# Delta rule's triangular inverse: one pass over four packed tiles instead of two pair passes through DRAM planes

## The chip, the cores and the metric

One core of a Trainium2 chip. The metric is the time of one execution on the device in microseconds (us). Engines: PE (TensorE), DVE (VectorE), ACT (ScalarE), POOL (GpSimd) and SP, which here only issues DMAs. The four compute engines each follow one common plan in order and wait on semaphores.

## The reference

Two layers; in each, a projection feeds three token mixers (gated linear attention, gated DeltaNet, latent attention), which are gated and merged. 256 context and 256 latent tokens make 512 tokens, D_MODEL 1024. What the change touches is inside the DeltaNet mixer, for 8 heads in 2 directions:

```python
l_strict = where(strict, einsum(k_beta, k) * decay, 0)
t_inv = triangular_solve(eye + l_strict, eye, lower=True, unit_diagonal=True)
u = t_inv @ v_beta
w = t_inv @ (k_beta * exp(g_cum))
att = where(incl, einsum(q, k) * decay, 0)
# scan over chunks: v_new = u - w s;  o = q_dec s + att v_new;  s = s*d + k_end^T v_new
```

## The kernel before

The kernel works in fp32 with token tiles of 128 (4 tiles, `tt`), and takes the two DeltaNet directions and two heads together: 4 systems (`u`) of 128 x 128 for a tile, 4 head pairs (`g`) in each of 2 layers (`l`), so 8 **rounds** (l,g). `schedule()` lists about 2550 items; `weave` merges lists by relative position. Each engine's block walks the list, so its order fixes the order on PE, ACT, DVE and POOL, and SP's DMAs as well (weight loads at the last use of the slot that they replace, scratch DMAs at their own items).

A round is made of these items:

- `dproj(l,g)`: projections `dqkv` of the pair (6 columns j of 8 matmuls in 4 pieces), ACT copy, five convolution taps on DVE (`cv`, line 1940), SiLU in ACT and DVE steps (`dsilu`, `dsil2`), and for q and k the norm: ACT square (`dnq`, line 1601), PE sum and ACT ln and exp (`dn`, PE waits for line 1601), DVE multiply (line 1964). The last two of its six steps have no projection matmuls of their own.
- `head(l,g)`, for each tile: `d1` (PE broadcasts the decays, DVE line 1972, ACT exp line 1610), `d2` (PE k k^T and q k^T; DVE writes the decayed matrices bLT, 512 columns, line 1983, and bATT, line 1986), `dt` (DVE transposes 256 columns, line 1994; SP stores the four 128 x 128 matrices to DRAM, lines 920 and 921). Then `db`: SP loads the 64 diagonal blocks of 32 x 32 in their rows from DRAM to 64 partitions (line 930) and beta (line 931). Then `sol`: POOL inverts the 64 blocks by forward substitution in 31 steps (lines 996 to 1004), and stores the blocks (line 1014) into zeroed 128 x 128 planes of XD.
- `invert(l,g)`, for two tile pairs p one after the other: `xl`, SP loads the planes of two tiles (lines 947 and 948) into 256 columns of O for each tile and into bXT; the second pair's load waits until the first pair's `dx6` has read O. `dv` transposes on DVE (lines 2008 and 2009). Then, tile by tile: `dx` (PE, 8 matmuls of 32 x 32, DVE copy line 2015), `dya` (8 matmuls, 4 DVE ops of 32 x 64, line 2021), `dyb` (8 matmuls, 4 ACT ops of 32 x 64, line 1626), `dx6` (4 matmuls of 64 x 64, ACT copy line 1619), `dy6` (4 matmuls, 2 ACT ops, lines 1632 and 1634). These put the blocks together to the inverse of 128.
- `d3`, for each tile: transposes of k and v on PE; ACT copies (line 1616), then DVE writes bKE (line 2002). DVE's part waits for ACT's.
- `scan(l,g,n)`, four steps: `sk`, `sq`, `st` (ACT copies to bVN, line 1637), `su` (PE waits for that copy; DVE line 2055), `sa`.

`gdn()` orders them: for g = 0 `weave(qk, zy)`, then invert with `d3`; for g = 1, 2 the second half of the next pair's q and k projections is woven with invert; then `head(l, g+1)` with a quarter of the round's share of merge work (`gate` and `ys` pieces, 4 matmul records each), then the scan with the v projections and the rest of that share. For g = 3 half of its share is woven with invert. So `sol(l, g+1)` has the scan of round g, and what follows until `dx(l, g+1)`, as its cover.

## Time and profile before

| | |
|---|---|
| median of 3 runs | 2557.88 us (2553.23 to 2560.52) |
| the profiled execution: its own time | 2558.39 us |
| its span, first to last instruction | 2556.6 us |
| mean granted TensorE clock | 0.935 of 2.4 GHz |
| busy: PE, weight loads, DVE, ACT, POOL | 2249.1, 1511.6, 957.2, 808.4, 351.3 us |
| bytes moved by DMA | 203.84 MB, mean 80 GB/s |

The busy time of PE is the union of its matmul records; when PE waits, the granted clock soon falls to 0.5 (1.2 GHz) and the matmuls after the wait take twice as long, so a stretch can show a busy PE that is slow. DeltaNet's rounds lie between 348 and 868 us in layer 0 and between 1750 and 2184 us in layer 1.

### The profile page before, as it was taken

What the parts mean: (1) busy time and instruction counts of PE and PEld (TensorE: products, weight loads), DVE (VectorE), ACT (ScalarE), POOL (GpSimd) and SP (SyncE); (2) the same over time, 40 slices, a digit from 0 to 9 for tenths busy, and PEclk for the clock granted to TensorE, in tenths of its full rate; (3) what the DMA queues carried; (4) which work ended last, traced back from release to release, by engine and by line L of the source; (5) the groups of instructions that cost most, each with busy time, mean ns of one, the idle gap of its engine ahead of it and who ended that gap; (6) DMA issues with size and microseconds to landing.
All of it is one profiled execution on the core that took longest, in us unless ns stands there. A gap on an engine that the chain in (4) does not pass through costs nothing. (4 is left out here: it accounts for less than half of the span.)

```text
span 2556.6 us, 32145 instructions
## 1 busy us (share of the span) xinstructions
PE 2249.1 (88%) x11226; PEld 1511.6 (59%) x11226; DVE 957.2 (37%) x2389; ACT 808.4 (32%) x2165; POOL 351.3 (14%) x568
## 2 busy tenths in 40 slices
PE   6998987798987978999999999988687886889998
PEld 3675555555554666555674447756465564766687
DVE  1023354554554324333331111246555563233321
ACT  2223333333433123444321122334323332235421
POOL 1000005052423000000000000001460532000000
PEclk8999989798988999999999999999797988999999
DMA  8215321121212112111222242113221312223233
GB/s 286 80 33 165 101 71 60 48 62 46 88 37 71 42 58 68 42 50 43 68 66 82 104 148 69 49 34 103 71 74 55 104 53 58 80 68 101 93 122 132
DMA packets 224735, 203.84 MB, mean 80 GB/s; under 512 B 29999, under 2 KB 220035, under 8 KB 224067
## 3 DMA queue, kind: packets, MB, share of 16 engines
q1 hardware_dynamic: 220608, 187.93, 23.9%
q0 software_dynamic: 2400, 13.52, 1.5%
q8 instruction: 95, 1.56, 0.3%
q10 hardware_dynamic: 1571, 0.34, 0.1%
q14 instruction: 61, 0.50, 0.1%
HBM read 184.91 MB, written 16.85 MB: 79 GB/s over the span
## 5 line engine op out<-in xcount | busy, mean ns | idle before, releaser
L1035 PE MATMUL bank<-hT,ring 128*128 128x512 f32 (+2 forms) x1856 | 727.3, 540 | 13.9 <-ACT WORK L1579 8.1
L1035 PEld LDWEIGHTS bank<-hT,ring 128*128 128x128 f32 (+1 forms) x1856 | 338.3, 192 | 280.4 <-issue 245.0
L1035 PE MATMUL bank<-ring,hT 128*128 128x256 f32 (+2 forms) x2112 | 465.2, 376 | 39.2 <-DVE O L1790 19.8
L1035 PEld LDWEIGHTS bank<-ring,hT 128*128 128x128 f32 x2112 | 389.2, 194 | 115.4 <-issue 37.0
L1035 PE MATMUL bank<-WORK 128*128 128x128 f32 (+5 forms) x2160 | 375.0, 324 | 43.0 <-issue 16.3
L1035 PEld LDWEIGHTS bank<-WORK 128*128 128x128 f32 (+2 forms) x2160 | 300.8, 196 | 144.9 <-issue 118.3
L1035 PE MATMUL bank<-yT,ring 128*128 128x512 f32 (+1 forms) x768 | 276.8, 494 | 0.0
L1035 PEld LDWEIGHTS bank<-yT,ring 128*128 128x128 f32 x768 | 139.2, 193 | 80.4 <-issue 71.5
L1004 POOL TENSOR_TENSOR WORK<-WORK 64x31 f32<-64x31 f32 (+15 forms) x248 | 150.3, 606 | 19.4
L1002 POOL TENSOR_TENSOR WORK<-WORK 64x31 f32<-64x31 f32 (+15 forms) x248 | 146.4, 590 | 19.5
L1940 DVE SCALAR_TENSOR_TENSOR WORK<-WORK,CW 128x512 f32<-128x512 f32 (+1 forms) x192 | 145.8, 760 | 3.2
L1384 ACT ACTIVATE E<-bank 128x512 f32<-128x512 f32 (+1 forms) x84 | 44.9, 535 | 298.2 <-PE bank L1035 297.8
L1023 POOL DMA_DIRECT2D yT<-xs x2 | 1.1, 564 | 902.8 <-PE bank L1035 902.8
L1035 PE MATMUL bank<-ring,WORK 128*128 128x512 f32 (+1 forms) x272 | 108.2, 536 | 0.0
L1038 PE MATMUL bank<-K,WORK 128*128 128x128 f32 (+1 forms) x506 | 89.1, 295 | 18.7 <-issue 9.9
L1038 PEld LDWEIGHTS bank<-K,WORK 128*128 128x128 f32 (+1 forms) x506 | 65.8, 150 | 58.9 <-issue 41.7
L1035 PE MATMUL bank<-O,WORK 32*32 32x32 f32 (+1 forms) x768 | 31.7, 241 | 73.3 <-DVE O L2009 69.5
L996 POOL TENSOR_TENSOR WORK<-WORK 64x1024 f32<-64x1024 f32 x8 | 15.2, 1904 | 583.2 <-DMA WORK<-BD 583.2
L1396 ACT ACTIVATE WORK<-bank 128x128 f32<-128x128 f32 (+3 forms) x182 | 47.1, 271 | 151.4 <-PE bank L1035 151.4
L1035 PE MATMUL bank<-MT,ring 128*128 128x512 f32 (+1 forms) x256 | 83.8, 486 | 2.7 <-DVE MT L1824 2.7
L1035 PEld LDWEIGHTS bank<-O,WORK 32*32 32x32 f32 (+1 forms) x768 | 23.6, 144 | 94.3 <-issue 89.0
L1579 ACT ACTIVATE WORK<-bank 128x512 f32<-128x512 f32 (+1 forms) x48 | 26.9, 560 | 162.7 <-PE bank L1035 162.7
(195 smaller groups left out, 2219.7 us busy)
## 6 DMA issues: line engine op xcount, KB each, us to landing
ring<-in_w_in_dram SPq DMA_DIRECT2D x92, 1024.0 KB, 5.4
ring<-in_ada_w_dram SPq DMA_DIRECT2D x24, 1024.0 KB, 6.0
ring<-in_w_branch_dram SPq DMA_DIRECT2D x24, 1024.0 KB, 5.0
LD<-WORK SPq DMA_DIRECT2D x64, 128.0 KB, 1.9
ring<-in_w_out_dram SPq DMA_DIRECT2D x8, 1024.0 KB, 5.0
ring<-in_mla_q_up_dram SPq DMA_DIRECT2D x8, 576.0 KB, 4.6
xs<-yT POOLq DMA_DIRECT2D x2, 2048.0 KB, 11.1
O<-XD SPq DMA_DIRECT2D x32, 128.0 KB, 2.5
```

The lines of the kernel that those rows point to most:

```text
L996: pool.tensor_tensor(a, a, bc(SLB[rows, :], 2, [q, BASE, BASE]), ALU.mult)
L1002: link(pool, "pool", pool.tensor_tensor(t, a[:, j + 1:BASE, j:j + 1].broadcast_to([q, m, w]), y[:, j:j + 1, 0:w].broadcast_to([q, m, w]), ...
L1004: ins = pool.tensor_tensor(y[:, j + 1:BASE, 0:w], y[:, j + 1:BASE, 0:w], t, ALU.subtract)
L1023: pool.dma_start(yT[:, :, :], xs[l]).then_inc(s_back, 16)
L1035: return nc.tensor.matmul(o, a, b, start=start, stop=stop, skip_group_check=True)
L1038: return nc.tensor.transpose(o, a, ident)
L1384: link(act, "act", nc.scalar.activation(dst, src, ACT.Abs))
L1396: ins = nc.scalar.activation(MT2[:, c0:c0 + w], ps[:, c0:c0 + w], ACT.Square, accum_out=mS[:, at + i:at + i + 1])
L1579: ins = nc.scalar.activation(PAD[:, 2 * pj + a0:2 * pj + 2, 2:258], ps[:, a0 * LC:T].rearrange("p (s n) -> p s n", n=LC), ACT.Copy)
L1940: ins = V_.scalar_tensor_tensor(acc, src, wv, acc, ALU.mult, ALU.add)
```

## The change

- **Packed triangles.** The forward direction's matrix is strictly triangular on one side and the backward one's on the other, so their sum in one 128 x 256 area (LTP) holds both. It is held twice, for even and odd g. `d2` now writes bATT first, then the decayed matrix in place in DC (512 columns), then the sum (256 columns), each waiting for the one before (`ln`).
- **Only diagonal blocks through DRAM.** A new step `dd` copies the diagonal blocks on ACT, 4 ops of 32 partitions x 128 elements a tile; `dt` transposes 64 columns instead of 256; the stores hold 32 KB a tile and direction pair instead of 128 KB. DRAM holds the 64 systems one after the other. `db` and `xl` are gone: POOL itself loads the blocks and beta, solves, stores, and loads the inverse blocks to LAND (128 partitions x 16 pieces of 128 B). The zeroed planes of XD and the two DMAs that zero them are gone.
- **One pass.** `invert` is `dv, dw, dx, dya, dyb, dx6, dy6`, each once for four tiles. `dv` makes 4 transposes of 128 columns (and for g = 0 a memset of XN, in O, after branch A's `yT`); `dw` is new: 12 ACT ops of 32 partitions x 256 elements that place the blocks; `dya` has 16 matmuls for four tiles instead of 32 and 2 DVE ops instead of 16; `dx6`'s copy (128 x 512) and half of `dy6`'s (64 x 512) move from ACT to DVE.
- **Order.** For g = 2, `head(l, 3)` comes ahead of `invert(l, 2)`: all of the q and k projections, then the head with 3 items of merge work, then invert with `d3` and 4 more; the early share is a half of 14 items instead of a quarter.
- **New waits.** The staging areas share space with bVN, which `st` writes: ACT's `st(l,g,0)` waits for the stores of round g+1 to land (of round 3 at most). `dt` and `d1` no longer wait for the copy PX; `dw` waits for the scan before and `dv`.

```diff
-PLANE = P * P + P
-TILE_D = 4 * PLANE
-BLOCK_D = BASE * P + BASE
+BLOCK_D = BASE * BASE
+SYSTEMS = 4 * 4 * NBLK
...
-        t = [[(k, l, g, tt) for k in ("d1", "d2", "dt")] for tt in range(TT)]
-        return weave(t[0], t[1]) + weave(t[2], t[3]) + [("db", l, g), ("sol", l, g)]
+        t = [[(k, l, g, tt) for k in ("d1", "d2", "dd", "dt")] for tt in range(TT)]
+        return weave(t[0], t[1]) + weave(t[2], t[3]) + [("sol", l, g)]
 
...
+        return [(k, l, g) for k in ("dv", "dw", "dx", "dya", "dyb", "dx6", "dy6")]
...
-            early = mine[:len(mine) // (2 if g == 3 else 4)]
+            early = mine[:len(mine) // (4 if g < 2 else 2)]
...
             if g == 0:
-                out += weave(qk, zy) + weave(invert(l, g), kv)
-            elif g < 3:
-                out += qk[:len(qk) // 2] + weave(qk[len(qk) // 2:], weave(invert(l, g), kv))
+                out += weave(qk, zy) + weave(invert(l, g), kv) + weave(head(l, 1), early)
+            elif g == 1:
+                out += qk[:len(qk) // 2] + weave(qk[len(qk) // 2:], weave(invert(l, g), kv)) + weave(head(l, 2), early)
+            elif g == 2:
+                n = len(early) // 2
+                out += qk + weave(head(l, 3), early[:n]) + weave(invert(l, g), kv, early[n:])
             else:
                 out += weave(early, weave(invert(l, g), kv))
-            if g < 3:
-                out += weave(head(l, g + 1), early)
...
+        LTP = area(1, 2 * TT * 256).rearrange("p (g s n) -> p g s n", g=2, s=TT)
...
+        STG = area(1, TT * P).rearrange("p (s n) -> p s n", s=TT)
+        STGT = bVN[:, 256:512].rearrange("p (s n) -> p s n", s=TT)
+        LAND = area(1, TT * P).rearrange("p (s n) -> p s n", s=TT)
+        LANDT = O[:, :, D - P:D]
+        XN = O[:, :, D - 2 * P:D - P]
+        PXA = bVN[:, 0:256].rearrange("p (s n) -> p s n", s=TT)
+        PXB = bS.rearrange("p (s n) -> p s n", s=TT)
...
+                    for r, src in ((0, STGT[:, tt, :]), (1, STG[:, tt, 2 * BASE:4 * BASE])):
+                        at = (4 * tt + 2 * r) * NBLK * BLOCK_D
+                        sp.dma_start(LD[0, at:at + 2 * NBLK * BLOCK_D].rearrange("(u p j) -> p u j", u=2, j=BASE),
+                                     src.rearrange("p (u j) -> p u j", u=2)).then_inc(s_lout, 16)
...
+                    pool.wait_ge(s_lout, 16 * 2 * TT * (n + 1))
+                    pool.wait_ge(s_beta, 128 * (l + 1))
+                    if n:
+                        pool.wait_ge(*done(("sol", (n - 1) // 4, (n - 1) % 4), "pool"))
+                    pool.dma_start(SLA[rows, :], systems(LD)).then_inc(s_lblk, 16)
+                    pool.dma_start(SLB[rows, :], BD[l, g].rearrange("t u (b i) -> (t u b) i", i=BASE)).then_inc(s_lblk, 16)
...
-                    if n == 0:
-                        pool.wait_ge(s_xzero, 32)
-                    else:
-                        for p in range(2):
-                            pool.wait_ge(s_xin[p], 64 * n)
-                    pool.dma_start(blocks(XD), y).then_inc(s_xout, 16)
+                    if n:
+                        pool.wait_ge(s_land, 16 * n)
+                    pool.dma_start(systems(XD), SLY[rows, :]).then_inc(s_xout, 16)
+                    pool.wait_ge(s_xout, 16 * (n + 1))
+                    if g:
+                        pool.wait_ge(*done(("dv", l, g - 1), "dve"))
+                        pool.wait_ge(*done(("dw", l, g - 1), "act"))
+                        pool.wait_ge(*done(("dyb", l, g - 1), "pe"))
+                    pool.dma_start(LAND[:, :, :].rearrange("p s (u c) -> p (s u) c", c=BASE),
+                                   XD[0, :].rearrange("(v p c) -> p v c", p=P, c=BASE)).then_inc(s_land, 16)
...
+                    for tt in range(TT):
+                        for p in range(NBLK // 2):
+                            for u in range(4):
+                                bj, bi = block_pairs(u)[p]
+                                c0, lt = tt * 2 * BASE + u % 2 * BASE, LTP[blk(bj), g % 2, tt, u % 2 * P:(u % 2 + 1) * P]
+                                ins = mm(ps[blk(bi), c0:c0 + BASE], lt[:, blk(bi)], x_plain(tt, u)[blk(bj), :])
...
+                elif k == "dya":
+                    _, l, g = it
+                    pe.wait_ge(*done(("dx", l, g), "dve"))
+                    for tt in range(TT):
                         for u in range(4):
...
+                            bj, bi = block_pairs(u)[u // 2]
+                            c0, h = tt * 2 * BASE + u % 2 * BASE, head_cols(u % 2)
+                            ins = mm(ps[blk(bi), c0:c0 + BASE], x_turned(tt, u)[blk(bi), :], PXA[blk(bi), tt, h])
...
+                elif k == "dd":
+                    _, l, g, tt = it
+                    act.wait_ge(*done(("d2", l, g, tt), "dve"))
+                    act.wait_ge(s_lout, 16 * 2 * TT * rounds(l, g))
+                    lt = DC[:, tt % 2, :].rearrange("p (u n) -> p u n", u=4)
+                    for b in range(NBLK):
+                        ins = nc.scalar.activation(STG[blk(b), tt, :].rearrange("p (u n) -> p u n", u=4),
+                                                   lt[blk(b), :, blk(b)], ACT.Copy)
+                elif k == "dw":
+                    _, l, g = it
+                    act.wait_ge(*done(("dv", l, g), "dve"))
+                    act.wait_ge(s_zero, 4 * l + 4)
+                    if g:
+                        scan_left(act, l, g - 1, NB - 1, "pe")
+                        act.wait_ge(*done(("dx6", l, g - 1), "pe"))
+                    for b in range(NBLK):
+                        half = slice(0, 2 * BASE) if b < 2 else slice(2 * BASE, 4 * BASE)
+                        nc.scalar.activation(two_heads(XN)[blk(b), :, :, blk(b % 2)],
+                                             two_heads((LAND if b < 2 else LANDT)[:, :, half])[blk(b)], ACT.Copy)
+                    for b in range(NBLK):
+                        for r in range(2):
+                            half = slice(2 * r * BASE, (2 * r + 2) * BASE)
+                            ins = nc.scalar.activation(two_heads(bXT[:, :, r * 256:(r + 1) * 256])[blk(b), :, :, blk(b)],
+                                                       two_heads((LAND if r else LANDT)[:, :, half])[blk(b)], ACT.Copy)
                 elif k == "dyb":
-                    _, l, g, tt = it
...
+                    _, l, g, n = it
+                    if n == 0:
+                        act.wait_ge(s_lout, 16 * 2 * TT * (rounds(l, min(g + 1, 3)) + 1))
...
-                    dec = DC[:, tt % 2, :].rearrange("p (r n) -> p r n", r=2)
-                    ins = V_.tensor_tensor(bLT[:, tt, :].rearrange("p (r n) -> p r n", r=2),
-                                           bc(ps[:, 0:256], 1, [P, 2, 256]), dec, ALU.mult)
+                    dec = DC[:, tt % 2, :]
+                    two_r = dec.rearrange("p (r n) -> p r n", r=2)
                     if tt in tiles(l):
-                        ins = V_.tensor_tensor(bATT[:, g % 2, tt, :].rearrange("p (r n) -> p r n", r=2),
-                                               bc(ps[:, 256:512], 1, [P, 2, 256]), dec, ALU.mult)
+                        ln(V_.tensor_tensor(bATT[:, g % 2, tt, :].rearrange("p (r n) -> p r n", r=2),
+                                            bc(ps[:, 256:512], 1, [P, 2, 256]), two_r, ALU.mult))
+                    ln(V_.tensor_tensor(two_r, bc(ps[:, 0:256], 1, [P, 2, 256]), two_r, ALU.mult))
+                    ins = V_.tensor_tensor(LTP[:, g % 2, tt, :], dec[:, 0:256], dec[:, 256:512], ALU.add)
                 elif k == "dt":
                     _, l, g, tt = it
...
+                    dve.wait_ge(*done(("dd", l, g, tt), "act"))
+                    dve.wait_ge(s_lout, 16 * 2 * TT * rounds(l, g))
+                    if g >= 2:
+                        scan_left(dve, l, g - 2, NB - 1, "pe")
+                    ins = V_.transpose(STGT[:, tt, :], STG[:, tt, 0:2 * BASE])
...
+                elif k == "dx6":
+                    ins = V_.tensor_copy(PXB, ps[:, :].rearrange("p (s n) -> p s n", s=TT))
+                elif k == "dy6":
+                    _, l, g = it
+                    dve.wait_ge(*done(("dw", l, g), "act"))
+                    ins = V_.tensor_scalar(two_heads(bXT[:, :, 256:512])[CH:P, :, :, 0:CH],
+                                           ps[CH:P, :].rearrange("p (s h n) -> p s h n", s=TT, h=2), -1.0, None, ALU.mult)
```

## Rows read from the trace of the kernel before

**Rows 1.** The page's part on busy time

```profile
PE 2249.1 (88%) x11226; PEld 1511.6 (59%) x11226; DVE 957.2 (37%) x2389; ACT 808.4 (32%) x2165; POOL 351.3 (14%) x568
```

**Rows 2.** The waits of the whole span: engine line waited for, us, times, longest

```profile
POOL WORK L996 <- DMA WORK<-BD: 583.2, 8, 108.6
...
PE bank L1035 <- DVE O L2009: 69.5, 23, 17.3
```

**Rows 3.** Stretches: length, PE, PEld, DVE, ACT, POOL busy, clock, DMA share, GB/s

```profile
462.00:483.00 21.00, 12.20 (x269) 9.61 (x268) 10.55 (x38) 7.48 (x30) 0.00 (x0) 0.50 0.18 52
690.00:724.00 34.00, 21.14 (x291) 11.72 (x289) 20.87 (x54) 18.03 (x48) 0.00 (x0) 0.74 0.16 48
...
1830.00:1849.00 19.00, 11.78 (x266) 9.41 (x266) 10.28 (x37) 7.90 (x31) 0.00 (x0) 0.59 0.10 30
...
2118.00:2136.00 18.00, 0.71 (x17) 0.68 (x18) 1.63 (x5) 1.08 (x3) 7.50 (x17) 0.64 0.29 74
```

**Rows 4.** PE in order of time: start, us, instruction, [idle before, releaser]

```profile
466.30 0.46 PE L1035 MATMUL bank<-O,WORK 32*32 32x32 f32 x16 [3.92 <-DVE O L2009]
...
708.22 0.46 PE L1035 MATMUL bank<-O,WORK 32*32 32x32 f32 x16 [5.31 <-DVE O L2009]
...
799.09 0.46 PE L1035 MATMUL bank<-O,WORK 32*32 32x32 f32 x16 [11.80 <-DVE O L2009]
...
2135.29 0.47 PE L1035 MATMUL bank<-O,WORK 32*32 32x32 f32 x16 [17.33 <-DVE O L2009]
```

**Rows 5.** From head (0,3) to dx(0,3), several engines; last, head (1,3)'s end

```profile
732.83 1.61 PE L1035 MATMUL bank<-WORK 128*128 128x128 f32 x13
...
736.54 0.76 DVE L1994 STREAM_TRANSPOSE WORK<-WORK 128x256 f32<-128x256 f32 x2
...
745.70 1.91 POOL L996 TENSOR_TENSOR WORK<-WORK 64x1024 f32<-64x1024 f32 x1 [75.56 <-DMA WORK<-BD]
...
789.91 0.24 POOL L1004 TENSOR_TENSOR WORK<-WORK 64x31 f32<-64x31 f32 x1
790.45 1.12 POOL L1014 DMA_DIRECT2D XD<-WORK  x1 [0.30 <-POOL WORK L1004]
...
798.17 0.45 DVE L2008 STREAM_TRANSPOSE WORK<-O 128x256 f32<-128x256 f32 x1 [13.05 <-DMA WORK<-XD]
...
2069.09 1.95 PE L1035 MATMUL bank<-WORK 128*128 128x128 f32 x16
```

**Rows 6.** Groups by form: count, busy us, mean ns, idle before

```profile
L1983 DVE TENSOR_TENSOR WORK<-bank,SQ 128x512 f32<-128x512 f32 x32 | 21.7, 685 | 3.4 <-PE bank L1035 3.2 <-ACT SQ L1610 0.2
...
L2021 DVE TENSOR_SCALAR O<-bank 32x64 f32<-32x64 f32 x128 | 28.1, 220 | 14.1 <-PE bank L1035 12.2
...
L2008 DVE STREAM_TRANSPOSE WORK<-O 128x256 f32<-128x256 f32 x32 | 13.7, 428 | 55.6 <-DMA WORK<-XD 55.5
...
L1616 ACT ACTIVATE WORK<-bank 128x256 f32<-128x256 f32 x32 | 12.1, 378 | 8.6 <-PE bank L1038 8.4
```

**Rows 7.** PE at the end of dproj(1,1), as in rows 4

```profile
1805.69 0.59 PE L1035 MATMUL bank<-hT,ring 128*128 128x512 f32 x1
...
1818.12 2.05 PE L1035 MATMUL bank<-RS,ONES 128*128 128x512 f32 x2 [10.79 <-ACT RS L1601]
...
1827.36 1.19 PE L1035 MATMUL bank<-RS,ONES 128*128 128x512 f32 x1 [4.64 <-ACT RS L1601]
```

**Rows 8.** ACT and PE at scan (0,2)'s first step

```profile
738.80 0.60 ACT L1637 ACTIVATE WORK<-bank 128x512 f32<-128x512 f32 x1 [3.32 <-PE bank L1035]
...
738.60 3.60 PE L1035 MATMUL bank<-hT,ring 128*128 128x512 f32 x8
742.04 1.05 PE L1035 MATMUL bank<-WORK 128*128 128x128 f32 x8
```

**Rows 9.** DMA issues: KB each, median us to landing

```profile
LD<-WORK SPq DMA_DIRECT2D x64, 128.0 KB, 1.9
...
XD<-WORK POOLq DMA_DIRECT2D x8, 256.0 KB, 4.1
```

More of the change, by code:

```diff
@@ L216, in head @@
     def head(l, g):
-        t = [[(k, l, g, tt) for k in ("d1", "d2", "dt")] for tt in range(TT)]
-        return weave(t[0], t[1]) + weave(t[2], t[3]) + [("db", l, g), ("sol", l, g)]
+        t = [[(k, l, g, tt) for k in ("d1", "d2", "dd", "dt")] for tt in range(TT)]
+        return weave(t[0], t[1]) + weave(t[2], t[3]) + [("sol", l, g)]
     def invert(l, g):
-        out = []
-        for p in range(2):
-            one, two = ([(k, l, g, 2 * p + i) for k in ("dv", "dx", "dya", "dyb", "dx6", "dy6")] for i in range(2))
-            out += [("xl", l, g, p)] + weave(one, two)
-        return out
+        return [(k, l, g) for k in ("dv", "dw", "dx", "dya", "dyb", "dx6", "dy6")]
     def scan(l, g, n):
@@ L854, in hybrid_block @@
         zg_index = {i: n for n, i in enumerate(zg)}
-        def plan_prev_tile(it):
-            before_it = kinds[it[0]][:nth(it, "order") - 1]
-            same = [i for i in before_it if i[3] % 2 == it[3] % 2]
-            return same[-1] if same else None
         def plan_prev(it, ks):
@@ L2034, in _ @@
                     if g == 3:
-                        for i in range(2):
-                            dve.wait_ge(*done(("dx6", l, g, 2 + i), "pe"))
+                        dve.wait_ge(*done(("dx6", l, g), "pe"))
+                        dve.wait_ge(*done(("dw", l, g), "act"))
                     for tt in tiles(l):
@@ L2064, in _ @@
                     if g == 3:
-                        for i in range(2):
-                            dve.wait_ge(*done(("dx6", l, g, 2 + i), "pe"))
+                        dve.wait_ge(*done(("dx6", l, g), "pe"))
+                        dve.wait_ge(*done(("dw", l, g), "act"))
                     if n:
```

237 lines of the change are left out of this document (84 added, 153 removed), and 2 rows, old and new, of the table PHASE.

## The prediction

> **What bounds the kernel now.** I read the page's busy times first: PE is busy 2249.1 of 2556.6 us [rows 1], so 307 us at most can come from waits, and some more from matmuls that run at the lower clock. The view of waits then shows which waits the change can reach: PE waits 69.5 us in front of `dx` for the DVE transposes of the loaded planes, more than for any other step of the DeltaNet part; POOL's 583.2 us in front of the solve cost nothing by themselves, since POOL has nothing else to do [rows 2]. The timeline of PE splits the 69.5 us. In rounds 1 and 2 of a layer the second pair's `dx` waits for its own load (5.31 us in round (0,2), the other three are like it); in round 0 both pairs wait (3.92 us before the first); in round 3 PE waits for the solve itself: 11.80 us in layer 0 and 17.33 us in layer 1 [rows 4]. The stretches show the lower clock: round (0,0)'s inversion runs wholly at 0.50, that of (0,2) at 0.74 with PE busy 21.14 of 34 us [rows 3]. So what bounds it is PE nearly everywhere, and chains of short steps around each inversion.
>
> **Part 1, one pass in round 0.** Before, PE stands idle from 462.38 us (466.30 less 3.92) and the next head starts at the end of the stretch, 483.3: 20.9 us; in layer 1 the same stretch takes 19.2 [rows 3, 4]. After, no load follows `yT`. The chain: memset and four transposes of 128 columns at a little over half of the 428 ns for 256 [rows 6], 1.7 us; `dx` for four tiles 1.6; DVE copy 0.6; `dya`, with the ACT work of `dw` in front of it. `dw` is 12 ops of 256 elements; the nearest row is 378 ns for 256 columns on all partitions [rows 6], so 4.2 us on ACT. DVE's part of `d3` waits for ACT's copy, which is queued behind `dw`, and DVE's `dya` behind that; this puts the end of `dya` at 8.0 us. Then `dx6` 1.8, its copy 0.8, `dy6` 1.9: 12.6 us. Saved: 8.3 and, with DVE's backlog in layer 1, 5.8. Here `dya`'s 16 DVE ops of 220 ns become 2, which I take at 0.38 each.
>
> **Part 2, one pass in round 1.** The 5.3 us load wait goes, and about 3 us of DVE ops; but DVE and ACT still carry the last projections' convolution, SiLU and norm, so the end of `dproj` ends last. I take 5 us in each layer; the bounds are 0 (that chain alone rules) and 12.9, all of PE's idle time in such a stretch (34 less 21.14) [rows 3].
>
> **Part 3, the head becomes longer.** DVE now waits between the parts of `d2`. A 512-column op takes 0.685 us by itself [rows 6] against a pitch of 0.60 back to back; two of them with their waits 1.5, the sum 0.36: 1.86 us a tile instead of 1.2, +2.6 for four. The transposes save 0.6. `dt` waits for ACT's `dd` (four ops, 1.1 us), which stalls DVE 1.2 us in each tile pair, +2.4. DVE ended 2.9 us behind PE (737.30 against 734.44) [rows 5]; now 7.3. PE doesn't wait in the head, but two things stand behind it. In rounds 0 and 1 ACT's `st` copy waits for the last store: DVE's end at +7.8 us from PE's end, issue and landing 2.5 (1.9 in [rows 9]), so 744.8 us on the clock of round (0,2), and 745.4 with the copy. PE wants it at 742.04, and its two pieces of cover, 3.60 us, are already counted [rows 8]. It stalls 3.5 us, with everything behind that copy on ACT's queue: four rounds, +14. The ends are 0, if stores land while PE is late anyhow, and 6.
>
> **Part 4, round 2's new order.** The last two steps of `dproj` have no matmuls; before, the inversion stood beside them. In layer 1's round 0 that end is seen almost bare: from the end of the last projection, 1806.28 us, to the last `dn`, 1827.36, 21.1 us with waits of 10.79 and 4.64 [rows 7]; there DVE had other work too. The steps' own durations add up to 14. I take 16, nearer to the sum as DVE has nothing else. The stretch of 34 us from 690 then takes 24: the last projection ends 4 us sooner without the inversion's matmuls between its pieces (695.9), +16, +2 for `dn`. That is -10. Then head 3; then invert with `d3` (about 10 us of PE) and four merge pieces of 1.8 each (3.60 for two) [rows 8]: 17.5, and 5 of PE idle until DVE, 7.3 us late, has done `dv`. The scan loses those pieces (-7.5) and some cover (+1.5). Layer 0: +6.5. In layer 1 pieces are half as long: -10 +15 +5 -3.8 +2.5 = +8.7.
>
> **Part 5, round 3's wait for the solve.** From head 3's end on PE to `dx` it was 799.09 - 734.44 = 64.65 us, and 2135.29 - 2071.04 = 64.25 in layer 1 [rows 4, 5]. This need grows by 3.8: +4.4 for DVE; the solve's start after the stores I leave as it is (SP's two loads become POOL's); from the solve's end, 790.15, to `dx` it was 8.9 [rows 5], with the store now in 64 pieces of 4 KB and the load in 2048 of 128 B, for which the nearest row is the store that scatters in such pieces, 4.1 [rows 9]; I take 2.5 for the store, 4.1 for the load and 1.7 for waking and transposes, 8.3 in all, so -0.6. PE's work in between was 52.9 (64.65 less 11.80) and 46.9; part 4 adds 16.5 (17.5 + 5 - 7.5 + 1.5) and 18.7. That makes 69.4 against 68.45: no stall in layer 0, 11.8 saved; 65.6 against 68.05 in layer 1: 2.45 left, 14.9 saved, and 1.85 of the second pair's load. The stretch of 18 us around layer 1's wait shows PE busy 0.71 and the clock at 0.64 [rows 3]; matmuls after such waits run at 1.2 GHz. Less waiting there gives about 3 us in each layer, -6.
>
> **At nothing:** the memset of bXT (POOL idle over 100 us before the first solve), the zeroing DMAs, the 16 matmuls fewer in a round (inside parts 1 and 4), SP's queue, which no longer stands in front of the planes' loads; weight loads wait for PE's slots, not for these.
>
> **Sum.** Round 0: -14.1; round 1: -10; `st`: +14; round 2: +15.2; round 3: -28.55; clock: -6. Together -29.45 us, against the profiled execution's own 2558.39 us: **2529 us**. The median of the runs is 0.5 us lower, which is nothing here.
>
> POOL's DMAs: the eight that POOL issues inside rounds land in 4.1 us while DVE works beside them [rows 9]. The Trainium skill, page SBUF — State Buffer, section "SBUF: two separate sides" (the box on DVE blocking DMA), says that POOL's descriptors can't be written while DVE runs an op that takes both ports, and gives 3.1 us instead of 0.62 for one such DMA; by that rule the three transfers in line on the solve's path would be some 7 us late and the sum about -15 instead of -29 (an estimate from the page's figures).
>
> **Rivals.**
> - *Larger gain, 2495.* The one pass takes the DVE chain short enough that all 69.5 us before `dx` go, and the `st` wait is covered. For it: DVE is busy only 20.87 of 34 us in such a stretch [rows 3]. Against it: ACT gets `dw` and `dd`, 4.2 us more in a round. 2558 - 69.5, given back 6 of new waits.
> - *No change, 2556.* Round 2's bare end takes the measured 21.1 instead of 16 in both layers and loses the clock, PE's stall in round 3 stays at 5, and round 1 gains nothing: +10 +8 +10 = 28.
> - *POOL's DMAs late, 2540.* Each of load, store, load takes 4.1 us and more; it decides where a solve ends last, (0,3), (1,3) and (1,1): three times 4.
> - *Slower, 2575.* Place: ACT's `st(l,g,0)` in rounds 0 and 1 and DVE's late end of the head. If DVE ends 12 us behind PE instead of 7.3, `su` stalls 8 us in four rounds (+18 over the forecast), `dv` of round 2 5 more in each layer (+10), and the need of the solve grows by as much in six (+19, as the spare of 1 us in round 3 is used up at once). It decides from about 9 us of lateness on. For it: DVE is busy 10.55 of 21 us even in the lightest stretch, and ops wait for one another; against it: nothing in the rows is that slow.
> - *The solve isn't moved in effect*, if round 3's head still waited for round 2: it reads areas held twice, so only DC and bVN could hold it. Part of the case without change.
>
> **How the numbers follow.** Forecast 0.47 (2515 to 2545 by itself), larger gain 0.16, POOL's DMAs 0.08, no change 0.14, slower 0.15. A measurement can tell about 0.3% from no change, 8 us. Faster: 0.47 + 0.16 + 0.08 and little of the fourth, 0.71; same 0.13; slower 0.16. The range leaves out the ends of the second and the last: 2498 to 2568.
>
> **What would show it.** In the new profile: `dx` has one wait a round, and in round 3 at most 3 us; PE waits 3 to 4 us for line `st` on ACT in rounds (l,0) and (l,1); a wait of over 10 us in front of `dn` at the end of round 2's projections; head 3's solve starts before invert 2's `dx`; DVE's groups of `dya` shrink from 28 us to 6. The forecast is wrong if `dx` still waits over 8 us in round 3, if `su` waits over 6 us, or if round 2's end takes over 21 us.

## The result, and the profile after

Median 2521.97 us (2517.47 to 2524.89, 4 runs) against 2555.62 us for the kernel before in the same session: ratio 0.9865, 95% interval 0.9848 to 0.9882. That is 1.35% faster and clear of noise, 7 us below the forecast of 2529 and inside its range. The profiled execution took 2524.81 us (span 2523.0), 33.6 us less than that of before; the mean granted clock is 0.941 where it was 0.935.

The page's busy times of the changed kernel (to set beside [rows 1]):

```profile
PE 2224.9 (88%) x10970; PEld 1497.6 (59%) x10970; DVE 942.9 (37%) x2271; ACT 849.4 (34%) x2205; POOL 365.7 (14%) x591
```

Of the 33.6 us, 24.2 are PE busy time and only 9.4 are idle time. Put down to the plan's items, 17.7 of the 24.2 are the records of `dx` to `dy6`: they keep PE busy for 44.7 us where it was 62.4. Only 3.5 of these come with the matmuls that the change drops (the 16 of `dya` a round, 256 records in all, since each matmul leaves two); the other 14.2 are the same matmuls of 32 x 32 and 64 x 64, issued for four tiles in a row instead of tile by tile. The last 6.5 us are spread over all other items, from -2.7 to +2.2 us each. What became of the waits shows in the view of waits, PE only: us in all, times, longest. First the kernel before:

```profile
PE bank L1035 <- ACT RS L1601: 34.2, 15, 10.8
...
PE bank L1035 <- DVE O L1790: 19.8, 8, 3.9
```

Then the changed kernel:

```profile
PE bank L1004 <- ACT RS L1575: 70.0, 17, 10.0
...
PE bank L1004 <- DVE O L2005: 25.5, 5, 6.9
PE bank L1004 <- DVE O L1784: 24.8, 8, 8.4
```

The wait in front of `dx` fell from 69.5 us [rows 2] to 25.5 (line 2005 is the transpose of the loaded blocks). In front of `dn`, the norm that ends the next pair's projections, it rose from 34.2 to 70.0: the wait moved one step up the plan and most of it stayed. The wait for branch A's gate work (`z2`, line 1790 before, 1784 now) rose by 5.0 us.

PE in order of time, the rows that answer to [rows 4] (start, length, and in brackets the idle time before; `dx` of rounds (0,0), (0,2), (1,0), (1,2), (1,3)), with the two `dn` of round 2's projections in front of the second:

```profile
469.46 0.23 PE L1004 MATMUL bank<-WORK 32*32 32x32 f32 x1 [1.91 <-DVE O L2005]
...
694.58 2.05 PE L1004 MATMUL bank<-RS,ONES 128*128 128x512 f32 x2 [5.79 <-ACT RS L1575]
702.77 2.04 PE L1004 MATMUL bank<-RS,ONES 128*128 128x512 f32 x2 [6.15 <-ACT RS L1575]
...
724.72 0.23 PE L1004 MATMUL bank<-WORK 32*32 32x32 f32 x1 [5.36 <-DVE O L2005]
...
1814.97 0.23 PE L1004 MATMUL bank<-WORK 32*32 32x32 f32 x1 [5.57 <-DVE O L2005]
...
2044.09 0.23 PE L1004 MATMUL bank<-WORK 32*32 32x32 f32 x1 [6.89 <-DVE O L2005]
...
2105.57 0.23 PE L1004 MATMUL bank<-WORK 32*32 32x32 f32 x1 [5.82 <-DVE O L2005]
```

Round 3's wait for the solve went from 11.80 us to nothing in layer 0 (`dx` follows other matmuls at 787.69 us) and from 17.33 to 5.82 in layer 1.

Groups by form, to set beside [rows 6]:

```profile
L1597 ACT ACTIVATE WORK<-SQ 32x128 f32<-32x128 f32 x128 | 39.3, 307 | 22.3 <-DVE WORK L1976 21.0
...
L1976 DVE TENSOR_TENSOR WORK<-SQ 128x256 f32<-128x256 f32 x32 | 13.6, 425 | 1.1
L1613 ACT ACTIVATE WORK<-O 32x256 f32<-32x256 f32 x32 | 13.2, 414 | 0.4
...
L1983 DVE STREAM_TRANSPOSE WORK<-WORK 128x64 f32<-128x64 f32 x32 | 7.5, 239 | 14.5 <-ACT WORK L1597 14.3
...
L2010 DVE TENSOR_SCALAR O<-bank 32x256 f32<-32x256 f32 x16 | 6.7, 420 | 0.6 <-PE bank L1004 0.3
```

`dya` on DVE (line 2010) shrank from 28.1 us to 6.7; ACT got `dd` (39.3 us, line 1597) and `dw` (12 ops of about 0.41, 4.9 us a round; lines 1608 and 1613). The sum of 256 columns (line 1976) takes 0.43, not 0.36.

By PE's clock time at the same plan item in both traces, the difference after less before runs as follows; each column is the change inside the stretch.

| stretch | forecast | layer 0 | layer 1 |
|---|---|---|---|
| head 0 to the end of the next projections | 0 | +6.6 | -1.2 |
| inversion of round 0 (part 1) | -8.3, -5.8 | -7.9 | -1.9 |
| head 1 and scan 0 (`st`) | +3.5 | +0.1 | +1.7 |
| inversion of round 1, with projections (part 2) | -5 | -5.0 | -6.0 |
| head 2 and scan 1 (`st`) | +3.5 | +0.4 | +1.0 |
| round 2 (part 4) | +6.5, +8.7 | +4.2 | +5.0 |
| round 3 (part 5, and 3 us of clock in each layer) | -14.8, -19.75 | -16.0 | -14.2 |

What lies before, between and after these stretches makes -0.4 us in all (-1.4, -0.7, +1.7). A single profile has noise of its own: head (0,0) starts between 346.1 and 354.3 us in the profiles of the changed kernel and the eleven kernels below, though their plans are the same up to there.

### The profile page after: what moved, and what is told of

It reads as the page before. It is cut to its first block and busy times, and to the rows that moved or that the text cites. A ratio compares the mean times of both kernels' runs of the same rounds, so it can differ in the third digit from the quotient of the medians.

```text
span 2523.0 us, 31417 instructions
## 1 busy us (share of the span) xinstructions
PE 2224.9 (88%) x10970; PEld 1497.6 (59%) x10970; DVE 942.9 (37%) x2271; ACT 849.4 (34%) x2205; POOL 365.7 (14%) x591
## 5 line engine op out<-in xcount | busy, mean ns | idle before, releaser
L1004 PE MATMUL bank<-WORK 128*128 128x128 f32 (+4 forms) x3056 | 408.3, 295 | 75.6 <-DVE O L2005 25.5
L1004 PEld LDWEIGHTS bank<-WORK 128*128 128x128 f32 (+3 forms) x3056 | 328.7, 177 | 189.4 <-issue 149.8
L1004 PE MATMUL bank<-RS,ONES 128*128 128x512 f32 (+1 forms) x64 | 42.0, 746 | 70.0 <-ACT RS L1575 70.0
L1004 PEld LDWEIGHTS bank<-ring,WORK 128*128 128x128 f32 x272 | 51.5, 190 | 39.7 <-issue 23.0
```

Of the source, the lines that this page charges most:

```text
L1004: return nc.tensor.matmul(o, a, b, start=start, stop=stop, skip_group_check=True)
```

## The experiments

Every time is a median, and every ratio is to runs of the kernel before in the same session; the changed kernel itself is at 2521.97 us, ratio 0.9865. The kernel before had medians of 2554.36 to 2561.21 us in the five sessions, so a difference between two kernels of different sessions is known only to some 5 us.

**Round 2 in its old order.**

```diff
-            early = mine[:len(mine) // (4 if g < 2 else 2)]
+            early = mine[:len(mine) // (4 if g < 3 else 2)]
...
-            elif g == 1:
-                out += qk[:len(qk) // 2] + weave(qk[len(qk) // 2:], weave(invert(l, g), kv)) + weave(head(l, 2), early)
-            elif g == 2:
-                n = len(early) // 2
-                out += qk + weave(head(l, 3), early[:n]) + weave(invert(l, g), kv, early[n:])
+            elif g < 3:
+                out += qk[:len(qk) // 2] + weave(qk[len(qk) // 2:], weave(invert(l, g), kv)) + weave(head(l, g + 1), early)
```

> The changed kernel with round 2 in the order of round 1 again (head 3 behind the inversion of round 2, a quarter of its merge pieces ahead of the scan). By the prediction's terms the new order is worth round 3's 28.55 us and 6 us of clock, less round 2's 15.2: 19 us, so 19 us slower than the changed kernel (about 2541), and PE waits 10 us and more in front of round 3's dx. The rival: the stretches of rounds 2 and 3 moved by -11.8 and -9.2 us in the changed kernel, and rounds with one pass in the old order, (0,1) and (1,1), moved by -5.0 and -6.0 on their own; with the same in round 2 and a second pair's load gone in round 3, the order would be worth 3 to 8 us only (2525 to 2530). If it is worth nothing: 2522.

2536.85 us (2534.79 to 2538.49), ratio 0.9923 (0.9908 to 0.9939): the order is worth 15 us, nearer to the forecast's 19 than to the 3 to 8 of the rival. Three waits come back, in the timeline of PE (the first `su` of round (0,2), `dx` of (0,3) and of (1,3)):

```profile
739.44 1.96 PE L1001 MATMUL bank<-WORK 128*128 128x128 f32 x8 [4.58 <-issue]
...
797.75 0.23 PE L1001 MATMUL bank<-WORK 32*32 32x32 f32 x1 [7.94 <-DVE O L2002]
...
2119.58 0.23 PE L1001 MATMUL bank<-WORK 32*32 32x32 f32 x1 [11.71 <-DVE O L2002]
```

The first is the `st` wait in round 2, of the size that the forecast had given to rounds 0 and 1 (4.4 us in layer 1's round 2). So the new order saves 8 us of solve wait in layer 0 and 6 in layer 1, and also 9 us of waits for stores in the two rounds 2, which I had not booked as its merit. Set stretch beside stretch, round 3 is 9.3 and 5.2 us shorter with the new order and round 2, in spite of the 9 us, 1.7 us longer in each layer: 11.2 us for the two rounds of both layers. Of the 13.7 us between the two profiled executions 3.7 lie ahead of head (0,0), where the plan is the same, so 15 may be a few us too much. My rival compared stretches of two rounds that had different waits to lose.

**No wait for the stores in rounds 0 and 1.**

```diff
-        STGT = bVN[:, 256:512].rearrange("p (s n) -> p s n", s=TT)
+        def STGT(g):
+            return (bVN[:, 256:512] if g in (0, 3) else VT[:, 1, 256:512]).rearrange("p (s n) -> p s n", s=TT)
...
-    act.wait_ge(s_lout, 16 * 2 * TT * (rounds(l, min(g + 1, 3)) + 1))
+    act.wait_ge(s_lout, 16 * 2 * TT * (rounds(l, 3 if g == 2 else g) + 1))
...
+                        if g < 3:
+                            dve.wait_ge(s_lout, 16 * 2 * TT * (rounds(l, g) + 1))
...
```

(The last wait is new: DVE's last step of the v projections writes VT and waits for the stores instead.)

> The changed kernel with the transposed diagonal blocks of heads 1 and 2 staged in VT, which is free then, instead of bVN, so that ACT's first st copy of rounds 0 and 1 no longer waits for the last stores to land. By the prediction's term (3.5 us in each of four rounds) it is 14 us faster (about 2508). The rival, from the changed kernel's trace: PE's waits in front of the first su are 0.50, 0.50, 1.32 and 1.42 us, so 3.7 us faster at most (2518). If ACT has no work behind it that PE wants and the wait is covered: no change.

2517.46 us (2513.95 to 2518.81), ratio 0.9843 (0.9826 to 0.9861). That is 4.5 us, near to what the four short waits in the trace add up to (3.7), and not 14; the intervals of this kernel and the changed one touch, so the waits gone from the trace (0.50, 0.50, 1.32, 1.42 us) carry this more than the medians do.

**DVE's `dt` behind the next pair's steps.**

```diff
-        t = [[(k, l, g, tt) for k in ("d1", "d2", "dd", "dt")] for tt in range(TT)]
-        return weave(t[0], t[1]) + weave(t[2], t[3]) + [("sol", l, g)]
+        t = [[(k, l, g, tt) for k in ("d1", "d2", "dd")] for tt in range(TT)]
+        dt = [("dt", l, g, tt) for tt in range(TT)]
+        return weave(t[0], t[1]) + weave(t[2], t[3]) [:4] + dt[:2] + weave(t[2], t[3])[4:] + dt[2:] + [("sol", l, g)]
...
+                    if tt >= 2:
+                        dve.wait_ge(*done(("dd", l, g, tt - 2), "act"))
```

> The changed kernel with the DVE transposes dt of each tile pair moved behind the next pair's first steps, so that DVE doesn't wait for ACT's dd (14.3 us of DVE waits in the whole kernel, 1.8 us a round). If the head's late DVE end is what costs the 6.6 us that the changed kernel loses in head (0,0) and what makes dx of round 2 late, it gives 1.8 us there and 1 to 2 us in front of dx of rounds (0,2), (1,0), (1,2) and (1,3): 5 to 8 us faster (2514 to 2517). The rival: DVE's own added work, the three steps of d2, sets its end, and the waits for dd lie where other work is missing anyway: within 2 us of the changed kernel.

2522.26 us (2521.18 to 2523.49), ratio 0.9867: no change in all. Behind head (0,0) the PE wait even grew, and another cause ends it; the timeline of PE there:

```profile
376.59 3.56 PE L1005 MATMUL bank<-ring,hT 128*128 128x256 f32 x8 [9.62 <-DMA ring<-in_w_in_dram]
```

SP stores a pair's blocks when `dt` is done and issues the next weights behind that; with `dt` later, the weights went out at 371.0 us instead of 363.8, and the stores' median landing in that window rose from 1.7 to 4.7 us because six of the eight then stood behind two loads of 1 MB. But the sum hides two effects. DVE did end its heads sooner (4.3 us behind PE in heads (0,1) and (0,2), where it was 5.4), and the stretch from head (0,0) to the end of the next projections is 3.1 us shorter. The later stores cost as much: PE's waits in front of the first `su` of rounds 0 and 1 are 1.41, 1.10, 2.19 and 2.29 us instead of 0.50, 0.50, 1.32 and 1.42. So the rival's number came out, but not its reason; what the waits for `dd` cost without the later stores was not tried.

**Two passes over one load.**

```diff
-        return [(k, l, g) for k in ("dv", "dw", "dx", "dya", "dyb", "dx6", "dy6")]
+        return [("dv", l, g), ("dw", l, g)] + [(k, l, g, p) for p in range(2) for k in ("dx", "dya", "dyb", "dx6", "dy6")]
...
-                    for tt in range(TT):
+                    for tt in (2 * q, 2 * q + 1):
```

> The changed kernel with its one load, one set of turned blocks and one dw, but with dx to dy6 run for tiles 0 and 1 and then for tiles 2 and 3. Part 1 has the chain from dx to dy6 at 12.6 less 1.7 us for memset and transposes; run a second time, without ACT's 4.2 us of dw in it, it costs 5 to 7 us in each round 0 (10 to 14), and in the other six rounds, where other work stands beside it, 1 to 2 each: 16 to 26 us slower (2538 to 2548). The rival: the gain came from the loads that are no longer waited for, and the second pass hides beside the first: round 0 loses 2 us in each layer and the others nothing, 4 us slower (2526).

2562.54 us (2561.07 to 2569.91), ratio 1.0029 (1.0019 to 1.0040): 40 us slower than with one pass, more than either theory said, and slower than the kernel before. The view of waits has a new group, and the timeline of round (0,2) shows where it comes from (line 2008 is the copy of `dx`'s result, 1991 is `d3` on DVE, 1590 `d3`'s copy on ACT, 1608 and 1613 are `dw`):

```profile
PE bank L1004 <- DVE WORK L2008: 38.7, 8, 5.4
```

```profile
736.21 0.40 ACT L1613 ACTIVATE WORK<-WORK 32x256 f32<-32x256 f32 x1
...
738.40 0.40 ACT L1613 ACTIVATE WORK<-WORK 32x256 f32<-32x256 f32 x1
738.82 0.38 ACT L1590 ACTIVATE WORK<-bank 128x256 f32<-128x256 f32 x1
739.29 0.76 DVE L1991 TENSOR_TENSOR WORK<-bank,WORK 128x256 f32<-128x256 f32 x2 [5.14 <-issue]
739.96 0.28 DVE L2008 COPY WORK<-bank 128x128 f32<-128x128 f32 x1
...
740.39 0.23 PE L1004 MATMUL bank<-WORK,O 32*32 32x32 f32 x1 [5.41 <-DVE WORK L2008]
```

With twelve items instead of seven to weave with `d3`, the first `d3` had slipped behind `dw`. ACT's copy then waited out `dw`, DVE's part of `d3` waited for the copy, and `dx`'s copy, already computed on PE, waited behind it. So this run changed two things. The next takes them apart.

**The same, with the first `d3` ahead of `dw`.**

```diff
+        for g in range(4):
+            i, j = out.index(("dw", l, g)), out.index(("d3", l, g, 0))
+            if i < j:
+                out[i], out[j] = out[j], out[i]
```

> The kernel with two passes again, but with the first tile's d3 ahead of dw, as the changed kernel has it. In the two-pass kernel before, d3 stood behind dw, and PE waited 5.4 us in front of the first dya in nearly every round: ACT's copy of d3 stood behind the 4.9 us of dw, DVE's d3 behind that, and DVE's copy of dx behind DVE's d3. If that order was the larger part of its 40 us, this kernel is 8 times 4 to 5 us faster than it (2523 to 2530), and one pass by itself is worth 1 to 8 us. If the second chain is what costs (my reading of part 1, 5 to 7 us in a round and more than I gave it outside of round 0), the order is worth 0 to 10 us and the time is 2552 to 2562. Between them, 2538 to 2546, both count.

2539.74 us (2536.89 to 2541.44), ratio 0.9938 (0.9924 to 0.9953). Both count: the place of one item is worth 23 us over eight rounds, the second pass 18 us. Measured from `dx` to the end of `dy6` it costs 4.4, 4.6, 2.4 and 3.5 us in layer 0's rounds and 3.8, 2.4, 4.2 and 2.4 in layer 1's, so about 4 in a round 0, not the 5 to 7 I gave it, and 2.4 to 4.6 in the others, not 1 to 2. They add up to 27.7 us, of which 10 come back elsewhere; 3 of the 10 lie between head (0,0) and the next projections' end, where the plan is the same in both kernels, and why is left open.

**Merge pieces into the bare end of the projections.** From here on the kernels are made from the one without the `st` wait.

```diff
-        share, at = (1, 1, 1, 2), 0
+        share, at = (3, 4, 4, 5), 0
...
-            early = mine[:len(mine) // (4 if g < 2 else 2)]
+            nt = (0, 5 + 2 * l, 6 + l, 0)[g]
+            tail, mine = mine[:nt], mine[nt:]
+            early = mine[:(3, 3, 7, 13)[g]]
...
+            if tail:
+                n = (nt + 1) // 2
+                put(out, ("dn", l, g + 1, 2), tail[:n])
+                put(out, ("dn", l, g + 1, 3), tail[n:])
```

(`put` inserts a list in front of an item.)

> The kernel without the st wait (2517.5 us), with 5 to 7 merge pieces of the scans of rounds 1 and 2 and of round 3 put in front of the last two dn of the projections woven with rounds 1 and 2, where PE waits 6.3, 4.9, 5.8 and 6.2 us in layer 0 and as long in layer 1. If these waits are PE's idle time to be had, pieces of 1.9 us (layer 0) and 0.95 us (layer 1) fill up to 11 us a round in layer 0 and 6 in layer 1, and what the scans lose of cover gives back a third: 15 to 25 us faster than the kernel it is made from (2493 to 2502). The rival: the scans' chains of short steps and the solves want the same pieces as cover, so the waits only move there: within 4 us (2514 to 2521).

2492.79 us (2489.54 to 2494.87), ratio 0.9755 (0.9740 to 0.9769): 25 us less than its parent by the medians, 22 by the two ratios, from the order alone; between the two profiled executions DeltaNet's rounds differ by 25.3. PE's waits for `dn`, 70.0 us in the changed kernel:

```profile
PE bank L1017 <- ACT RS L1588: 44.4, 19, 10.6
```

**v pieces there instead.** The merge shares stay as they were.

```diff
+            if g in (1, 2) or (g == 0 and l):
+                vp = pieces(("dqkv", l, g + 1, 4)) + pieces(("dqkv", l, g + 1, 5))[:2]
+                put(out, ("dn", l, g + 1, 2), vp[:3])
+                put(out, ("dn", l, g + 1, 3), vp[3:])
+                vs = [i for i in vs if i not in vp]
```

> The kernel without the st wait (2517.5 us), with six of the eight pieces of the v projections (1.88 us each in both layers) put in front of the last two dn of the next round's projections, for rounds 1 and 2 and layer 1's round 0, in place of standing in the scan behind. PE's waits there, 11 to 15 us in each of five places, are filled. If the scans keep enough cover with their merge pieces, about 50 us of waits go and up to half comes back: 25 us faster (about 2492). The rival as above: the scan of 16 or 12 short steps loses 11 us of cover and waits for DVE and ACT instead: within 4 us, or slower in layer 1, where the merge pieces are only 0.95 us long.

2504.22 us (2502.74 to 2505.05), ratio 0.9802: 13 us, half of the hoped gain. Beside the merge-in-tail kernel it loses 9 us in layer 0's rounds, with a new wait of 5.80 us in front of `dx(0,3)`. In layer 1 it gains 16 us from head (1,0) to the end of scan (1,2) and gives 16 back behind it:

```profile
2082.61 0.23 PE L1016 MATMUL bank<-WORK 32*32 32x32 f32 x1 [18.49 <-DVE O L2021]
```

From head (1,3)'s end on PE to that `dx` it is 71.2 us, against 70.5 in the changed kernel and 67.4 in the merge-in-tail kernel: the work taken out of this interval only uncovered the solve.

**The new order for all rounds, or for rounds 1 and 2.** Merge pieces in the tail as above (with shares of 14, 18, 17 and 23), all heads after the first ahead of the inversion before them.

```diff
...
+            if g < 3:
+                out += weave(qk, zy if g == 0 else [])
+                out += weave(head(l, g + 1), early[:3]) + weave(invert(l, g), kv, early[3:])
...
```

> The merge-in-tail kernel (2492.8 us) with the order that the change gives to round 2 given to rounds 0 and 1 as well: projections, next head, inversion, scan; and six v pieces in front of the last two dn in layer 1's round 0. Heads 1 to 3 then all stage in bVN, and no st copy waits. In layer 1 the distance from a head's end on PE to its dx was 68 to 71 us in every round of the last two kernels, whatever stood between, so the solve bounds these rounds. If so, a head that is 25 to 30 us earlier takes these waits (3 to 12 us in front of dn or dx in rounds (1,0), (1,1), (1,2)): 8 to 15 us faster (2478 to 2485). The rival: the inversion no longer stands beside the projections of rounds 0 and 1, so each of these stretches loses 10 to 15 us of PE's cover, as round 2's did (+4 and +5 us), in four rounds: 2500 to 2510.

> The same, with round 0 left in its old order. Rounds 1 and 2 have the new one. If the solve bounds layer 1's round (1,1) only from head (1,1), which is not moved here, the gain is half of that of the kernel before: 4 to 8 us (2485 to 2489). If lost cover decides, 2496 to 2502, between the merge-in-tail kernel and the all-forward one.

2496.10 us (2487.99 to 2500.51), ratio 0.9763, and 2503.11 us (2500.68 to 2505.70), ratio 0.9791: neither beats the merge-in-tail kernel, and the second is slower than both it and the all-forward one, which neither of its theories had (up to 2502). Its profiled execution reached head (0,0) 5 us after the all-forward kernel's, where the plans are the same, so part of its distance is not the order's. The stretches differ by layer: layer 0's rounds got 9 us longer than the merge-in-tail kernel's with the new order in both kernels, layer 1's got 8 us shorter when all rounds had it and stayed the same with rounds 1 and 2 alone (both kernels also have the six v pieces in layer 1's round 0, so these 8 us are not the order's alone). Every round of the new order shows one new wait for DVE after the head, as rounds (0,1) and (1,1) of the all-forward kernel:

```profile
604.24 0.23 PE L1016 MATMUL bank<-WORK 32*32 32x32 f32 x1 [4.74 <-DVE O L2017]
...
1917.14 0.23 PE L1016 MATMUL bank<-WORK 32*32 32x32 f32 x1 [6.18 <-DVE O L2017]
```

**Each layer with its own order, and then cover for `dx`.** The second kernel adds, between the next head and `dx`:

```diff
...
+                if l == 0:
+                    inv = weave(invert(l, g), kv, early[6:])
+                    put(inv, ("dx", l, g), early[3:6])
+                else:
+                    inv = weave(invert(l, g), kv, early[3:])
+                    put(inv, ("dx", l, g), vp[:3])
+                    vp = vp[3:]
+                out += inv
...
```

> Layer 0 as in the merge-in-tail kernel, layer 1 as in the all-forward kernel. From the end of layer 0's DeltaNet part to that of layer 1 they took 1283.5 us (834.5 to 2118.1) and 1276.9 us (842.3 to 2119.2), and to its end layer 0 took 8 us less in the first. If the two layers' parts add up, 2492.8 less 6 to 9 us: 2484 to 2487. The rival: the all-forward kernel's gain in layer 1 stood on a later start of weights or of DVE's queue there, and doesn't come here: 2493.

> The kernel before, with three pieces between the next head and dx (merge pieces of 1.9 us in round (0,2), v pieces of 1.88 us in layer 1's rounds 0 to 2, where the two left of round 0 are two), where PE waits 6.0 to 6.4 us for DVE, which ends the head that much behind PE. If that wait is DVE's lateness, as part 3 of the prediction has it (7.3 us), the pieces hide 4 to 5.6 us in each of four rounds, less a third given back in the scans: 10 to 16 us faster than the kernel before (2470 to 2475). The rival: layer 1's rounds are bound by the time from a head to its dx, so there only the pieces' place changes: layer 0's 4 us alone (2481).

2483.03 us (2482.18 to 2483.91), ratio 0.9695 (0.9678 to 0.9712), and 2471.82 us (2470.03 to 2473.61), ratio 0.9652 (0.9637 to 0.9667). The first is 1 us beyond the range of its first theory, 10 us from its rival; the second is inside the range of its first. The last one is 2% faster than the changed kernel with the same matmuls; its page and waits:

```profile
PE 2212.1 (90%) x10970; PEld 1491.3 (60%) x10970; DVE 943.9 (38%) x2271; ACT 849.2 (34%) x2205; POOL 367.9 (15%) x591
```

```profile
PE bank L1043 <- ACT RS L1614: 31.8, 17, 4.9
...
PE bank L1043 <- DVE O L2048: 19.6, 6, 10.3
```

PE's waits in front of `dx` fell from 6.02, 5.86, 6.19 and 6.37 us to 2.59, 2.43, 1.10 and 1.30 in the four rounds with pieces there. In round (1,3), behind the scan that gave up its v pieces, it rose from 3.04 to 10.25 us.

## Why the prediction was right, and where it was not

The sum, 29.45 us, was 4.1 short of the 33.6 measured, and the forecast's mechanism decided: one pass where the second load was waited for, and round 3's head, and with it the solve, taken ahead. But the small error of the sum is made of larger ones that cancel, and that they cancel is luck: `st` cost 11 us less than forecast and round 2 six less, while the stretches from head 0 cost 5 more and layer 1's rounds 0 and 3 gained 9 less. Below, "-7.9 for -8.3" is measured for forecast.

- **Part 1, layer 0:** -7.9 for -8.3. DVE's transposes, `dw` beside `dx` and one wait of 1.44 us in front of `dx6` are there as worked out. **Layer 1:** -1.9 for -5.8. The step that failed is taking the same chain with only "DVE's backlog" off: there `dx` waits 5.57 us, and it waits for the solve, as the end of that chain shows (POOL, then DVE, in order of time):

```profile
1806.40 0.57 POOL L976 DMA_DIRECT2D XD<-WORK  x1 [0.29 <-POOL WORK L969]
1809.55 1.23 POOL L982 DMA_DIRECT2D WORK<-XD  x1 [2.58 <-DMA XD<-WORK]
...
1813.93 0.89 DVE L2005 STREAM_TRANSPOSE O<-WORK 128x128 f32<-128x128 f32 x4 [2.67 <-DMA WORK<-XD]
```

But half of this miss doesn't recur where the plan of this stretch is the same: in the kernels with the old order for round 2, without the `st` wait and with merge pieces in the tail, the wait is 2.75 or 2.76 us, and the stretch 5.4 us shorter than before; the stretch ahead of it is 0.3 us longer than before there, instead of 1.2 shorter. The first of them:

```profile
1825.18 0.23 PE L1001 MATMUL bank<-WORK 32*32 32x32 f32 x1 [2.75 <-DVE O L2002]
```

- **Part 2:** -5.0 and -6.0 for -5 each. The wait did go to the end of `dproj`: PE waits 1.5, 6.3 and 4.9 us in front of the last three `dn` that stand beside round (0,1)'s inversion, where it was nothing, 0.8 and 2.2.
- **Part 3, the head:** the step that failed is "two things stand behind it": there is a third. DVE's added time, 4.4 us for the forecast, was 5.5 and 5.0 in the heads 3 and 2.9 to 3.9 in heads 1 and 2. But in head (0,0) branch A's gate work (`z`, line 1784) is behind it on DVE and PE's next projections wait for that: 8.45 us where it was 3.86, and 6.6 us lost by the end of the stretch. The row of 16 records at 397.09 us makes 1.7 more of it: 5.41 us at a granted clock of 0.72, 3.72 before (at 393.93 us) at 1.00. The timelines of DVE show the last `z2` op at 368.64 before and at 371.90 after, although the head began 1.4 us sooner.

```profile
368.64 0.69 DVE L1790 TENSOR_TENSOR O<-O,E 128x512 f32<-128x512 f32 x1
```

```profile
370.57 0.69 DVE L1774 TENSOR_TENSOR E<-E,bank 128x512 f32<-128x512 f32 x1 [1.69 <-ACT E L1529]
...
371.90 0.69 DVE L1784 TENSOR_TENSOR O<-O,E 128x512 f32<-128x512 f32 x1
```

- **Part 3, `st`:** +14 was 3.2 by stretches and 4.5 by experiment. ACT did wait, 2.46 us each time (the copy at 498.97 us on ACT's own timeline), but it cost PE only 0.50, 0.50, 1.32 and 1.42 us. Two things were smaller than I took them: `dt` ended 5.4 us behind PE in layer 0 and 6.2 or 6.3 in layer 1 instead of 7.8, and from there to ACT's copy it was 2.2 us instead of 2.5. Together that is 2.7 of the 3.0 us that are missing in layer 0. The term of 3.5 was a difference of two estimated times, multiplied by four. In the old order's round 2 the same wait is 4.58 us.

```profile
498.97 0.60 ACT L1631 ACTIVATE WORK<-bank 128x512 f32<-128x512 f32 x1 [2.46 <-DMA LD<-WORK]
```

- **Part 4:** +4.2 and +5.0 for +6.5 and +8.7. The last projection ended 695.9 us on the old clock, as predicted, and the stretch from head 3's end to the inversion's took 22.5 us, as predicted (17.5 and 5; PE waits 5.36). The bare end took 16.0 us with `dn` in both layers, where I had 18. Layer 1's scan got 5.5 us shorter, where I had 1.3: losing the four merge pieces did not uncover its short steps further.
- **Part 5:** layer 0 lost all 11.80 us of wait, and layer 1 11.5 instead of 14.9: the need from head to `dx` became 70.5 us, not 68.05. DVE's end is 5.0 us later behind PE's instead of 4.4. From the end of the solve to `dx`, which I took as 0.6 us less than before, it is 1.6 us more, and most of that is the last load: it landed after 6.2 us, where the other seven rounds took 4.2 to 4.4, and SP had issued a weight load of 1 MB 0.8 us ahead of it.

```profile
2097.40 0.37 SPq L895 DMA_DIRECT2D ring<-in_w_in_dram  x1
...
2098.21 1.21 POOL L982 DMA_DIRECT2D WORK<-XD  x1 [2.58 <-DMA XD<-WORK]
...
2104.54 0.89 DVE L2005 STREAM_TRANSPOSE O<-WORK 128x128 f32<-128x128 f32 x4 [8.97 <-DMA WORK<-XD]
```

  What I left out is that one pass shortens round 3 as well. From `dx` to the end of `dy6` the stretch shrank by 8.6 us in layer 0, of which 3.4 are merge pieces that moved in front of `dx`; the second-pass experiment prices that pass alone at 2.4 to 3.5. The 6 us for the clock are not seen as a term of their own; outside `dx` to `dy6` PE's busy time fell by 6.5 us in all, so a term of about this size fits but isn't shown.
- **The order as a whole:** parts 4, 5 and the clock made 19 us; undoing it gave 15. The 15 include 9 us of waits for stores in round 2 that the new order spares and the forecast did not have.
- **The signs.** "`dx` has one wait a round" and `dya` shrinking to 6 us came. Round 3's `dx` waits 5.82 us in layer 1, not "at most 3", and `st` 0.5 to 1.4, not 3 to 4. The "wait of over 10 us" in front of `dn` came as two, 5.79 and 6.15. "Head 3's solve starts before invert 2's `dx`" did not come: POOL starts it at 732.17 us, 7.4 us after that `dx` at 724.72 (6.2 in layer 1), because DVE ends head 3 at 723.80 us and stores and loads follow. Still it starts 5.8 us before that inversion ends, where the kernel before started it 21.8 us behind (745.70 against 723.92).

```profile
732.17 1.90 POOL L961 TENSOR_TENSOR WORK<-WORK 64x1024 f32<-64x1024 f32 x1 [2.62 <-DMA WORK<-BD]
```

- **POOL's DMAs late (0.08):** it fell. Medians from issue to landing, changed kernel, to set beside [rows 9]:

```profile
LD<-WORK SPq DMA_DIRECT2D x64, 32.0 KB, 1.7
...
WORK<-LD POOLq DMA_DIRECT2D x8, 256.0 KB, 3.3
...
XD<-WORK POOLq DMA_DIRECT2D x8, 256.0 KB, 2.9
WORK<-XD POOLq DMA_DIRECT2D x8, 256.0 KB, 4.3
```

Together 10.5 us on the solve's path; the same three steps on the two queues of before took 3.5, 4.1 and 2.6, so 10.2. The Trainium skill's rule on POOL's descriptors and DVE (page SBUF — State Buffer, section "SBUF: two separate sides") lets such a DMA wait until the DVE op that holds both ports has ended. The prediction worked out some 7 us from the page's figures, as an estimate, and the trace doesn't show them. DVE's ops beside these 24 transfers last at most 0.75 us each, so by the rule as the page words it less was to be expected. Nor do the landings follow DVE: the load issued at 427.76 us took 4.4 us with DVE busy for 3.9 of them, the one at 2098.21 took 6.2 with DVE idle (part 5). Which of these DVE ops hold both ports the trace doesn't tell, so the rule is neither confirmed nor refuted.

- **Larger gain (0.16)** took the idle 69.5 us of `dx` as gain. 44.0 of them went, and 35.8 came back in front of `dn`. The last kernel, at 2472 us, shows that most of this time was to be had, by the order of the plan and not by this change.
- **Slower (0.15):** its place was right (DVE behind PE at the head's end makes `dx` of round 2 wait), but the lateness was 5.4 to 8.3 us in the heads 1 to 3, below the 9 it needed (head 3 comes nearest, 8.3 and 8.1; the solve's need had room for that in layer 0). It was 10.3 in head (0,0) alone, with no `st` behind it. The kernel with two passes did end slower than before, by a mechanism I had only inside part 1: `d3` behind `dw`.

## What to carry to other kernels

When a load or a solve on the path gets faster, look at once for what PE waits for next, in the same view, and ask whether independent matmuls can be put exactly there: here the change bought 34 us, and moving pieces in the plan another 45 (from the kernel without the `st` wait to the last one), with no matmul changed. But count each interval that has a fixed need (here head (1,3) to its `dx`: 67 to 71 us in the changed kernel and all eleven made from it): pieces taken from it come back as wait, so each layer may want another order. And where several engines follow one plan, an item's place is a cost on every engine's queue: one cheap copy behind 4.9 us of `dw` was worth 23 us.

## What the runs showed that I had not expected

- Small ops are hardly cheaper than larger ones: ACT took 307 ns for 32 x 128 and 0.41 us for 32 x 256, where 128 x 256 took 378 ns [rows 6]; a PE matmul of 32 x 32 records 0.21 us and one of 64 x 64 0.26. On DVE one op of 32 x 256 took 0.42 us, where four of 32 x 64 take 0.88.
- A chain of three DVE ops that wait for each other advanced at 0.72 us for 512 columns against 0.60 back to back (issue times 364.83, 365.55, 366.27), less than the 0.75 I had for each.
- Eight stores of 32 KB landed 1.7 us after issue (median) with four of them ahead of two 1 MB loads on SP's queue, and 4.7 us with two ahead.
- The load of the inverse blocks lands late when a 1 MB weight load was issued just ahead of it, on another queue. Over all twelve kernels that have this load it took 4.2 to 4.6 us with no such load in the 2.9 us before it, 4.7 to 4.8 with one 2.2 to 2.8 us ahead, 5.3 at 1.8 us, 5.9 and 6.0 at 1.0, 6.2 at 0.8 and 6.4 at 0.6. Two microseconds on the solve's path thus hang on where SP's next weight load falls.
